# Score and forget-sum products of two heads, interleaved between lower and upper rows of the array

**Trace summary.** The page is one execution under the profiler, slowest core; times in us unless marked ns, Lnnn a source line. Parts: engine busy times, 40 slices in busy tenths (PEclk is TensorE's granted clock), DMA queues, the critical chain, the costliest instruction groups (busy, mean ns, idle before and its releaser), DMA issues. The chain is left out here.

```text
span 1677.8 us, 21122 instructions
## 1 busy us (share of the span) xinstructions
PE 1548.1 (92%) x8094; PEld 896.6 (53%) x8094; DVE 615.6 (37%) x1260; ACT 322.8 (19%) x700; POOL 312.7 (19%) x341
## 2 busy tenths in 40 slices
PE   5999999999999999998999687999989999999966
PEld 3867666664467787777755433344334434333422
DVE  2002544242373646254568742421111111111128
ACT  1002222342232223231201201111111111111121
POOL 6000000000029994000001421111111111111100
PEclk8998999999999999999999889999999999999988
DMA  9313110123153125214740157999999999999765
GB/s 341 120 50 109 27 51 0 51 71 104 52 153 128 68 83 175 83 47 157 247 157 27 42 197 290 384 407 405 411 422 402 400 411 409 406 410 421 300 242 252
DMA packets 103231, 357.15 MB, mean 213 GB/s; under 512 B 27243, under 2 KB 27371, under 8 KB 77011
## 3 DMA queue, kind: packets, MB, share of 16 engines
q1 hardware_dynamic: 78998, 300.80, 46.5%
q0 software_dynamic: 15520, 39.17, 6.2%
q10 hardware_dynamic: 8614, 15.84, 2.7%
HBM read 330.70 MB, written 37.64 MB: 220 GB/s over the span
## 5 line engine op out<-in xcount | busy, mean ns | idle before, releaser
L1978 PE MATMUL bank<-arena 128*32 128x512 f32 (+2 forms) x1536 | 334.0, 612 | 20.8 <-DMA arena<-in_w_up 20.8
L1978 PEld LDWEIGHTS bank<-arena 128*32 128x32 f32 (+2 forms) x1536 | 120.5, 137 | 201.7 <-issue 199.5
L1986 PE MATMUL bank<-arena 128*32 128x512 f32 (+2 forms) x768 | 168.6, 598 | 0.7 <-DVE arena L2720 0.7
L2714 DVE TENSOR_TENSOR arena<-arena,bank 128x256 f32<-128x256 f32 x46 | 19.4, 421 | 320.6 <-ACT arena L2372 320.6
L1965 POOL DMA_INDIRECT expert_rows<-arena x46 | 46.5, 1011 | 481.2 <-PE bank L1971 414.1
L1189 PE MATMUL bank<-arena 128*128 128x272 f32 x512 | 128.1, 398 | 1.3 <-DMA arena<-in_w_in 1.0
L429 PE MATMUL bank<-arena 128*128 128x272 f32 x480 | 113.0, 398 | 4.7 <-DVE arena L1847 2.4
L1986 PEld LDWEIGHTS bank<-arena 128*32 128x32 f32 (+2 forms) x768 | 55.0, 134 | 110.3 <-issue 109.4
L1189 PEld LDWEIGHTS bank<-arena 128*128 128x128 f32 x512 | 93.3, 190 | 24.8 <-issue 4.0
L658 PE MATMUL bank<-arena 128*128 128x272 f32 x384 | 106.4, 424 | 0.0
L429 PEld LDWEIGHTS bank<-arena 128*128 128x128 f32 x480 | 92.1, 193 | 25.2 <-DVE arena L1847 3.3
(11 more groups left out here) (462 smaller groups left out, 2127.0 us busy)
## 6 DMA issues: line engine op xcount, KB each, us to landing
arena<-in_w_gate SPq DMA_DIRECT2D x64, 1024.0 KB
arena<-in_w_up SPq DMA_DIRECT2D x64, 1024.0 KB
arena<-in_w_down SPq DMA_DIRECT2D x64, 1024.0 KB, 14.7
arena<-in_w_ada SPq DMA_DIRECT2D x12, 2048.0 KB, 9.8
arena<-in_w_in SPq DMA_DIRECT2D x11, 2048.0 KB, 9.6
arena<-expert_rows SPq DMA_DIRECT2D x8, 2048.0 KB, 25.4
gate_logits<-arena ACTq DMA_DIRECT2D x16, 272.0 KB, 2.3
arena<-gate_logits SPq DMA_DIRECT2D x8, 544.0 KB, 5.1
```

The costliest lines, as they stand in the source:

```text
L1978: mm = nc.tensor.matmul(out[rows].rearrange("p (a n) -> p a n", a=2), x[:, k, rows], gate_up_slot(n)[:, :, k, :], start=k == 0, stop=k == ...
L1986: mm = nc.tensor.matmul(out[rows, :], h[:, k, rows], down_slot(n)[:, k, 512 * half:512 * half + 512], start=k == 0, stop=k == 1)
```

**Timings so far.**

| | us |
|---|---|
| median of 3 runs | 1693.15 |
| lowest, highest | 1683.87, 1707.82 |
| span of the profiled execution | 1677.8 |
| TensorE busy | 1548.1 |
| VectorE busy | 615.6 |
| ScalarE busy | 322.8 |
| first to last score product | 144.5 to 287.3 |

**Reference program.**

```python
def _fox_prompt(q, k, v, logf):          # q,k,v (B,S,H,D), logf (B,S,H)
    scale = hd ** -0.5
    big_f = jnp.cumsum(logf, axis=1)
    ...                                  # for each block of 128 queries:
        s = jnp.einsum('bqhd,bkhd->bhqk', qc, k) * scale + jnp.transpose(fc, (0, 2, 1))[..., None] - fk
        s = jnp.where(pc[:, None] >= pos[None, :], s, -jnp.inf)
        p = jax.nn.softmax(s, axis=-1)
        return jnp.einsum('bqhk,bkhd->bqhd', p, v)
```

**Modification.** The selection matrix E8 and the negative forget sums nF get second copies, at the same offsets in partitions 64 to 71 (filled by GpSimd and ScalarE). Two heads, an even and the following odd one, are scored together, in the order: even scores (rows 0 to 63), odd forget sums (rows 64 to 71), even forget sums (rows 0 to 7), odd scores (rows 64 to 127). A pair is issued in every second job, behind the transposes of that job instead of ahead of them.

```diff
     E8 = const(H, P, p=H)
+    E8_odd = at(c - H * P, H, P)[64:64 + H]
...
     nF = const(TOK, p=H)
+    nF_odd = at(c - TOK, TOK)[64:64 + H]
...
-            fill(E8, (1.0, 0.0), (eq, 0, 1, [[-1, H], [0, P]]))
+            for one_of in (E8, E8_odd):
+                fill(one_of, (1.0, 0.0), (eq, 0, 1, [[-1, H], [0, P]]))
...
             step(nc.scalar.mul(nF[:, 0:SEQ], bank[5][0:H, :], -1.0))
+            step(nc.scalar.mul(nF_odd[:, 0:SEQ], bank[5][0:H, :], -1.0))
...
             def scores(j):
                 t, h = JOBS[j]
-                if j >= len(SB):
-                    pe.wait_ge(s_exp.sem, j - len(SB) + 1)
-                n, r = P * (t + 1), slice(HD * (h % 2), HD * (h % 2) + HD)
-                out = SB[j % len(SB)][:, 0:n]
-                nc.tensor.matmul(out, fq[r, h // 2, t * P:(t + 1) * P], fk[r, h // 2, 0:n], start=True, stop=False)
-                s_mm.inc(nc.tensor.matmul(out, E8[:, h, :], nF[:, 0:n], start=False, stop=True))
+                if j + 1 >= len(SB):
+                    pe.wait_ge(s_exp.sem, j + 1 - len(SB) + 1)
+                n, low, high = P * (t + 1), slice(0, HD), slice(HD, P)
+                even, odd = (SB[i % len(SB)][:, 0:n] for i in (j, j + 1))
+                q, k = fq[:, h // 2, t * P:(t + 1) * P], fk[:, h // 2, 0:n]
+                nc.tensor.matmul(even, q[low], k[low], start=True, stop=False)
+                nc.tensor.matmul(odd, E8_odd[:, h + 1, :], nF_odd[:, 0:n], start=True, stop=False)
+                s_mm.inc(nc.tensor.matmul(even, E8[:, h, :], nF[:, 0:n], start=False, stop=True))
+                s_mm.inc(nc.tensor.matmul(odd, q[high], k[high], start=False, stop=True))
...
-            for j in range(len(SB)):
-                scores(j)
+            scores(0)
...
             prob_transposes(0)
+            scores(2)
             for j, (t, h) in enumerate(JOBS):
-                if j + len(SB) < len(JOBS):
-                    scores(j + len(SB))
                 if j + 1 < len(JOBS):
                     prob_transposes(j + 1)
+                if j % 2 and j + 3 < len(JOBS):
+                    scores(j + 3)
                 m = j // 4
                 projection(pe, m, j % 4 // 2, j % 2, RING)
```

More of the change, by code:

```diff
@@ L156, in build @@
     lvl = const(6, P)
+    E8_at = c
     E8 = const(H, P, p=H)
+    E8_odd = at(c - H * P, H, P)[64:64 + H]
     sel_at = c
@@ L166, in build @@
     sm, beta, gdec, logf = const(NT, 24), const(NT, H), const(NT, H), const(NT, H)
+    nF_at = c
     nF = const(TOK, p=H)
+    nF_odd = at(c - TOK, TOK)[64:64 + H]
     cT, w24 = const(KD, QUAD), const(KD, 24)
```

**Outcome.** Slower: a run takes 2.7% more time than it did.

The changed kernel takes 1741.31 us (median of 4 runs, 1739.09 to 1744.44), the kernel before 1695.87 us beside it; the ratio is 1.027, 95% interval 1.023 to 1.031. It is slower by about 45 us, where 1681 was forecast.

What follows compares the result with a forecast made beforehand. The prediction took TensorE to bound the kernel in the 143 us of prompt attention. From 1693 us it took off 11.3 for overlap and added about 0.6 for the copy, and forecast 1681 us, range 1665 to 1696.

Steps and rivals of the forecast that it cites:

- TensorE bounds attention, so what it saves comes off: Prompt attention, 143 us: TensorE is busy 48.97 of 50 us, so any time it saves shortens the kernel.
- Banks are asked for no earlier than the next transposes ask anyway, so waits should grow little: Paired scores in attention: their bank needs come no earlier than those of the next transposes; little added waiting, no figure.
- The way to the slower side: Attention: nothing overlaps, paired scores reach maxima and exponentials late, 0.5 us in each of 32 jobs; 1710 us, no own chance.
- Only the middle two of the four overlap, which saves 11.3 us: Score and forget-sum products of a head pair: just the two 8-row ones run together, saving 11.3 of 52.7 us.
- A change of product height drains the array: Score and forget-sum products in attention: neighbours of 64 and 8 rows cannot overlap, seen as 0.76 us idle at one head.
- The second copy of the forget sums, 0.6 us: Copying the forget sums to the upper partitions adds about 0.6 us, as a 128x512 copy took 0.58.

**Why the prediction was wrong.**

**The main cause.** Slower by 2.7%, 1741.3 us against 1695.9, because the change moved the score products from ahead of the probability transposes to behind them. Behind TensorE's last work of a job, VectorE and ScalarE need time to bring the next probabilities, 2.5 us where a copy of the convolution stands ahead of them; the scores used to run meanwhile on TensorE. Behind the transposes they covered nothing. TensorE idled 31.7 us in attention instead of 5.9, and its granted clock there fell from 0.92 to 0.80; its busy time rose by 17.9 us, although overlapping products took some away. Moving the scores behind the transposes in the kernel before, with nothing else of the change, gave 1745.2 us, a ratio of 1.031 (1.025 to 1.038); there attention had 19.4 us more idle time and 31.9 us more busy time, at the same clock of 0.80. Keeping the whole change and covering the wait with the projection products instead gave 1680.9 us, 0.9955 (0.993 to 0.998).

**TensorE bounds attention, so what it saves comes off: right of the kernel before, and the trap.** TensorE was busy 98% of the stretch because of its order of work, which hid a chain over VectorE and ScalarE that took about as long as the work beside it. The statement was used as if it would survive a change of that order.

**"Banks are asked for no earlier than the next transposes ask anyway, so waits should grow little": the step that failed.** It compared the wait that the scores themselves need with one already there, and that much is true. It did not ask what TensorE would do during that wait. The idle time before the transposes went from 3.8 to 29.3 us.

**The way to the slower side: right in kind, wrong in mechanism and size.** It was priced at 1710 us, with scores coming late for the maxima, 0.5 us for each of 32 jobs. The maxima waited for scores no longer than before (VectorE's waits for them: 10.8 us in attention, 15.7 us before); the probabilities' transposes waited for exponentials instead. Idle time grew by 0.8 us a job, and the rival left out the clock, behind which busy time grew by 17.9 us. With products of the identity in the gaps, whose results are not used, the clock came back to 0.95 and the time fell from 1741.3 to 1723.6 us (to a ratio of 1.019), though waits of 16.7 us before the transposes stayed.

**Only the middle two of the four overlap, which saves 11.3 us: right.** With the wait covered, the four products were busy 39.9 us instead of the 52.5 us of before, 12.6 us less; undoing the alternation in that kernel made attention 13.0 us longer (162.7 against 149.7 us). The gain was there in the changed kernel as well, under the loss: without the alternation it took 1765.3 us. That the kernel with the wait covered took 1680.9 us where 1681 was forecast is luck: it is another kernel than the forecast one, and the kernel before took 1689.9 us on that chip, so it gained 9 us and not 12. The forecast's own terms, 1693.15 - 11.3 + 0.6, come to 1682.4; the 1.4 us to 1681 have no term.

**A change of product height drains the array: held up.** It was read from an odd head, whose weights for the forget sum were loaded only when the scores had ended, although the rows differed. With the forget sums padded with zeros to 64 rows, at the same places and with the same banks, all four products overlapped two by two, attention fell to 123.3 us and the time to 1654.5 us, 0.985 (0.979 to 0.991) of the kernel before. The Trainium skill has a rule for this ("TensorEngine Tiling (Array Packing)", Key Properties): "Changing tiling mode (not just tile) drains the TensorE". By that rule 8 and 64 rows count as two modes, and the trace agrees: the second product begins 1.05 us behind the first where the heights differ and 0.01 us behind it where they are equal.

**The second copy of the forget sums, 0.6 us: right in size, but off the path.** The copy takes 0.59 us on ScalarE. In the kernel before and in the changed one alike, the first score product begins 2.6 us behind the product that gives the forget sums (at 144.48 behind 141.85 us, at 148.51 behind 145.89 us), so the copy did not delay it. Attention began 4.0 us later, and that delay was there in full at 139.7 us, ahead of the copy. 1.7 us of it arose in one group of products that took 37.2 instead of 35.5 us; what caused the delay stays open.

**What to carry to other kernels.**

Before moving an instruction, look at which wait stands next to it in the new place and which it was hiding in the old one; an engine at 98% may be full only because of its order. On TensorE idle time is paid twice where it also lowers the granted clock, so put independent work, here the projection, over the wait. And where products are to share the array by rows, give neighbours the same height: zeros in the other 56 rows cost no time that these runs show, and the four products ran two by two, in 1.9 instead of 3.3 us.

**What the hardware showed beyond this.**

- **The clock fell behind short waits and came back only later.** In the changed kernel, TensorE was busy 1.97 of 4 us from 240 us; in the next 4 us it was busy all the time at a clock of 0.54, and the projection piece that takes 2.00 us at full clock took 3.99 us. The next piece, at 252.66 us, took 2.00 us again. The two levels are 2.4 and 1.2 GHz. Windows of 4 us, columns as above:

```profile
240.00:244.00 4.00, 1.97 (x12) 1.25 (x11) 3.76 (x10) 1.04 (x3) 0.00 (x0) 1.00 0.84 320
244.00:248.00 4.00, 4.00 (x9) 1.56 (x9) 0.87 (x2) 0.00 (x0) 0.00 (x0) 0.54 0.01 5
```

- **The clock also fell with no wait at all.** In the kernel with the projection first, TensorE shows as busy without a gap from 240 us, yet the granted clock was 0.57 up to 244 us, 1.00 up to 248 us, and behind the start of the pair at 247.24 us it went down again, to 0.78 and then 0.50:

```profile
248.00:252.00 4.00, 4.00 (x14) 2.09 (x14) 0.00 (x0) 0.35 (x1) 0.00 (x0) 0.78 0.00 0
252.00:256.00 4.00, 4.00 (x12) 2.96 (x11) 0.00 (x0) 0.00 (x0) 0.00 (x0) 0.50 0.00 0
```

  With all four overlapped, attention ran at 0.99, and the projection products were busy 67.3 us instead of 75.6. These 8.3 us are most of the difference between the 26.4 us that equal heights gave in attention and the 15.9 us that the four products themselves gave. Two products at once in the array did not lower the clock. Why it falls in the kernel with unequal heights, the runs do not show.
